# Cast the weights of three stages to bf16 in DRAM ahead of their use, and turn the attention tiles first in the merge

**Trace summary.** How to read it: one execution, slowest core, us unless ns; L and a number is a source line. 1 busy time by engine, 2 the same in 40 slices (tenths; PEclk the granted TensorE clock), 3 DMA queues, 4 the chain that set the end, 5 groups by cost and what they waited for, 6 DMA issues and landing times. The chain is left out here.

```text
span 3426.0 us, 65942 instructions; the slowest of 8 cores (3390.5 to 3426.0 us)
## 1 busy us (share of the span) xinstructions
PE 3025.3 (88%) x21869; PEld 1506.9 (44%) x21869; DVE 1457.9 (43%) x3312; ACT 1307.1 (38%) x2827; POOL 1161.6 (34%) x928
## 2 busy tenths in 40 slices
PE   2699999999989996788883699999589999999999
PEld 1244444444546664344441344444234444444444
DVE  1255555555634443568782366656411111111111
ACT  1154444456669895465552233333010011001100
POOL 1043434343640000454442378888601100110011
PEclk7899999999989998899996799999789999999999
DMA  8936454347743334864446744544493101110111
GB/s 206 168 98 170 148 163 143 118 128 180 198 134 106 122 125 75 258 219 159 147 144 161 165 152 170 199 167 160 123 174 91 44 25 56 62 44 25 56 50 38
DMA packets 229096, 442.89 MB, mean 129 GB/s; under 512 B 20416, under 2 KB 99296, under 8 KB 227744
## 3 DMA queue, kind: packets, MB, share of 16 engines
q1 hardware_dynamic: 192960, 396.07, 35.6%
q0 software_dynamic: 35808, 42.60, 9.1%
HBM read 328.95 MB, written 152.25 MB: 140 GB/s over the span
## 5 line engine op out<-in xcount | busy, mean ns | idle before, releaser
L339 PE MATMUL pP<-ARB,hxT 128*128 128x512 bf16 x1920 | 436.9, 381 | 14.7 <-DVE spare L469 14.7
L339 PE MATMUL pP<-WA,hxT 128*128 128x512 bf16 (+1 forms) x2112 | 385.2, 334 | 42.3 <-DMA WA<-w_in 28.1
L2034 ACT ACTIVATE sgl<-pG 128x512 f32<-128x512 f32 x176 | 105.1, 597 | 775.3 <-PE pG L2009 775.3
L1970 POOL TENSOR_TENSOR xo<-xo,z 128x512 f32<-128x512 f32 x64 | 80.9, 1264 | 865.1 <-DVE z L2052 865.1
L2009 PE MATMUL pG<-hx2T,Wg 128*128 128x512 bf16 x1408 | 336.0, 382 | 36.4 <-DMA Wu<-w_u 36.4
L2046 DVE TENSOR_TENSOR actT<-pU,sgl 128x512 bf16<-128x512 f32 x176 | 121.7, 692 | 527.5 <-PE pU L2014 527.5
L2014 PE MATMUL pU<-hx2T,Wu 128*128 128x512 bf16 x1408 | 334.4, 380 | 0.0
L2025 PE MATMUL pO<-Wd,actT 128*128 128x512 bf16 x1408 | 305.2, 379 | 3.8 <-DMA Wd<-w_d 3.8
L339 PEld LDWEIGHTS pP<-ARB,hxT 128*128 128x128 bf16 x1920 | 184.1, 98 | 234.4 <-issue 26.1
L339 PEld LDWEIGHTS pP<-WA,hxT 128*128 128x128 bf16 x2112 | 173.9, 98 | 238.3 <-issue 57.6
L906 PE MATMUL pMg<-hxTm,W5m 128*128 128x512 bf16 x1024 | 247.1, 385 | 28.3 <-ACT GT L1012 15.3
(11 more groups left out here) (228 smaller groups left out, 5068.1 us busy)
## 6 DMA issues: line engine op xcount, KB each, us to landing
xt<-x SPq DMA_DIRECT2D x96, 512.0 KB, 5.5
ARW<-w_mod SPq DMA_DIRECT2D x12, 2048.0 KB, 10.2
Vr<-VA SPq DMA_DIRECT2D x67, 258.0 KB, 8.5
VA<-VAo SPq DMA_DIRECT2D x66, 258.0 KB, 3.6
SG<-GT SPq DMA_DIRECT2D x32, 512.0 KB, 5.3
HS<-H SPq DMA_DIRECT2D x32, 512.0 KB, 3.1
Ht<-HS SPq DMA_DIRECT2D x32, 512.0 KB, 6.0
sgT<-SG SPq DMA_DIRECT2D x8, 2048.0 KB, 7.9
```

Source lines behind the costliest of these rows:

```text
L339: mm = pe.matmul(bank[:, 0:w], lhsT=hxT[:, T % RING, kc, :], rhs=WA(u.kind)[:, kc, c0:c0 + w], start=(kc == 0), stop=(kc == 7))
L2034: ac.activation(out=sgl[:, q % 3, :], in_=pG[q % 3][:], func=AF.Silu).then_inc(s_sil, 1)
```

**Starting point.**

| what | value |
| --- | --- |
| time, median of 3 runs | 3418.73 us (3416.15 to 3772.91) |
| the profiled execution | 3427.55 us |
| its span, slowest core | 3426.0 us |
| cores, span | 3390.5 to 3426.0 us |
| TensorE busy | 3025.3 us, 88% of the span |
| VectorE, ScalarE, GpSimd busy | 43%, 38%, 34% |
| mean granted TensorE clock, slowest core | 0.950 |
| DMA, hardware queue | 396.07 MB |
| DMA, software queue | 42.60 MB |
| TensorE's wait for the constants at the head of the gate stage | 13.6 us |
| TensorE's wait for Wd in the feed-forward | 3.8 us |
| load of sgT, 2048 KB, issue to landing | 7.9 us median |
| cast load of one half of W, 1024 KB, issue to landing | 45.0 us median |
| GpSimd's time for one issue of such a load | 0.92 us |

**Task.**

```python
def reference(...):
    sh1, sc1, g1, sh2, sc2, g2 = split(silu(c) @ w_mod + b_mod, 6)
    hx = rmsnorm(x, norm1_g) * (1.0 + sc1) + sh1
    hc = rmsnorm(ctx, norm1_g) * (1.0 + sc1c) + sh1c
    px = hx @ w_in      # q_a k_a v_a o_a gates_a q_b k_b v_b merge
    pc = hc @ w_in
    _, st_f, st_b = mlstm_bidir(mlstm_inputs(pc), zero_state)
    hx_a, _, _ = mlstm_bidir(mlstm_inputs(px), (st_f, st_b))
    na_x = neighbourhood_attention(qx_b, kx_b, vx_b, kc_b, vc_b, rpb)
    ha = rmsnorm(hx_a, mlstm_norm_g) * sigmoid(px['o_a'])
    g_a, g_b = split(sigmoid(px['merge']), 2)
    mix_x = (g_a * (ha @ w_a) + g_b * (na_x @ w_b)) @ w_o
    x_new = x + g1 * mix_x
    hx2 = rmsnorm(x_new, norm2_g) * (1.0 + sc2) + sh2
    return x_new + g2 * ((silu(hx2 @ w_g) * (hx2 @ w_u)) @ w_d)
```

**Modification.** GpSimd casts the weights from DRAM to DRAM ahead of use: those of the scan's merge gates (B5m), W5 (B5o) and Wa, Wb and Wo (Ba, Bb, Bo) in 12 pieces paced by the attention's products, those of the feed-forward (Bg, Bu, Bd) in 12 pieces, two in each of the first six groups of the merge. The stages then load the bf16 copies from SyncE's queue, in contiguous pieces; the SBUF tiles are laid out by piece, and the operands are indexed to match. At the head of the merge the attention tiles are loaded first and TensorE turns them, and VectorE copies them, ahead of the output gates and of the norms. The hunks left out change only indices in that way, the list of bank uses (in the same order as TensorE's program) and the pieces of Wd.

```diff
         with nc.Block() as block:
-            @block.gpsimd
-            def pool_prog(po):
-                for c in range(4):
-                    po.dma_start(out=g.W5m[:, :, c * 512:(c + 1) * 512], in_=g.w_in[:, 6176 + c * 512:6688 + c * 512].rearrange("(k p) n -> p k n", p=128)).then_inc(g.s_w5m[c], 16)
-
             @block.sync
...
                 sp.dma_start(out=g.cst[:], in_=g.consts.rearrange("p (a b) -> p a b", a=4)).then_inc(s_cst, 16)
+                for c in range(4):
+                    sp.wait_ge(g.s_b5m[c], 16)
+                    sp.dma_start(out=g.W5m[:, c].rearrange("p k n -> p (k n)"), in_=g.B5m[c]).then_inc(g.s_w5m[c], 16)
                 sp.wait_ge(s_rows, 1)
...
 
+def cast_ffn_weights(g, po, q):
+
+    if q < 8:
+        a, b = FF_PIECES[q // 2]
+        dst, src, sem = ((g.Bg, g.w_g, g.s_bg), (g.Bu, g.w_u, g.s_bu))[q % 2]
+        po.dma_start(out=dst[q // 2].rearrange("p (k n) -> p k n", k=8), in_=src[:, a * 128:b * 128].rearrange("(k p) n -> p k n", p=128)).then_inc(sem[q // 2], 16)
+    else:
+        a, b = FD_PIECES[q - 8]
+        po.dma_start(out=g.Bd[:, a * 1024:b * 1024].rearrange("p (m n) -> p m n", n=1024), in_=g.w_d[a * 128:b * 128, :].rearrange("(m p) n -> p m n", p=128)).then_inc(g.s_bd, 16)
+
+
 UNITS = [[(0, h) for h in range(6)], [(1, h) for h in range(6)], [(0, 6), (0, 7), (1, 6), (1, 7)]]
...
                     for kc in range(8):
-                        mm = pe.matmul(gate_slot(u)[:], lhsT=g.W5m[:, kc, n * 128:(n + 1) * 128], rhs=hxT[:, i % 2, :, kc, :], start=(kc == 0), stop=(kc == 7))
+                        mm = pe.matmul(gate_slot(u)[:], lhsT=g.W5m[:, n // 4, kc, (n % 4) * 128:(n % 4 + 1) * 128], rhs=hxT[:, i % 2, :, kc, :], start=(kc == 0), stop=(kc == 7))
                     mm.then_inc(s_mu, 1)
...
                     po.tensor_tensor(out=BM[:, h], in0=Bias[:, h].unsqueeze(1).to_broadcast([128, 3, 384]), in1=Mk[:, 3:6], op=ALU.add).then_inc(s_bm, 1)
+                kp = lambda v: v.rearrange("(k p) n -> p k n", p=128)
+                pk = lambda v: v.rearrange("p (k n) -> p k n", k=8)
+                for q in range(12):
+                    po.wait_ge(s_pv, 20 + 8 * q)
+                    if q < 4:
+                        po.dma_start(out=pk(g.B5m[q]), in_=kp(g.w_in[:, 6176 + q * 512:6688 + q * 512])).then_inc(g.s_b5m[q], 16)
+                    elif q < 6:
+                        po.dma_start(out=pk(g.B5o[q - 4]), in_=kp(g.w_in[:, 512 * q:512 * q + 512])).then_inc(g.s_b5o, 16)
+                    else:
+                        dst, src = ((g.Ba, g.w_a), (g.Bb, g.w_b), (g.Bo, g.w_o))[(q - 6) // 2]
+                        po.dma_start(out=pk(dst[q % 2]), in_=kp(src[:, (q % 2) * 512:(q % 2 + 1) * 512])).then_inc(g.s_bab, 16)
 
...
         sb = lambda name, shape, dt=F32: ps.enter_context(nc.sbuf_tensor(name, list(shape), dt))
-        W5, Wa, Wb, Wo = [sb(n, [128, 8, 1024], BF16) for n in ("W5", "Wa", "Wb", "Wo")]
+        W5, Wa, Wb, Wo = [sb(n, [128, 2, 8, 512], BF16) for n in ("W5", "Wa", "Wb", "Wo")]
         gA, g1B, scB, shB = [sb(n, [128, 1024]) for n in ("gA", "g1B", "scB", "shB")]
...
             def pool_prog(po):
-                kp = lambda v: v.rearrange("(k p) n -> p k n", p=128)
-                for h in range(2):
-                    po.dma_start(out=W5[:, :, h * 512:(h + 1) * 512], in_=kp(g.w_in[:, 2048 + h * 512:2560 + h * 512])).then_inc(s_w5o[h], 16)
-                for h in range(2):
-                    po.dma_start(out=Wa[:, :, h * 512:(h + 1) * 512], in_=kp(g.w_a[:, h * 512:(h + 1) * 512])).then_inc(s_wa[h], 16)
-                    po.dma_start(out=Wb[:, :, h * 512:(h + 1) * 512], in_=kp(g.w_b[:, h * 512:(h + 1) * 512])).then_inc(s_wb[h], 16)
-                for h in range(2):
-                    po.dma_start(out=Wo[:, :, h * 512:(h + 1) * 512], in_=kp(g.w_o[:, h * 512:(h + 1) * 512])).then_inc(s_wo[h], 16)
-
                 def rstd_h(t):
...
                             shift_x(4 * i - 2 + n // 2)
+                        if i < 6 and n == 6:
+                            cast_ffn_weights(g, po, 2 * i)
                         if i + 1 < NGRP and n in (2, 4):
...
                             rstd_x(4 * i + j // 2 - 1)
+                        if i < 6 and j == 6:
+                            cast_ffn_weights(g, po, 2 * i + 1)
                 for s in (2, 3):
...
 
+                def load_w(W, src, h, sem):
+                    sp.dma_start(out=W[:, h].rearrange("p k n -> p (k n)"), in_=src[h]).then_inc(sem[h], 16)
+
+                load_na(0)
+                load_na(1)
                 load_hx(0)
+                sp.wait_ge(g.s_b5o, 32)
+                load_w(W5, g.B5o, 0, s_w5o)
                 load_h(0)
+                load_w(W5, g.B5o, 1, s_w5o)
                 load_h(1)
...
                     sp.dma_start(out=row[:], in_=g.ROWS[8 * k:8 * k + 8].rearrange("k p -> (k p)").partition_broadcast(128)).then_inc(s_row, 16)
+                load_na(2)
+                load_na(3)
                 load_h(2)
                 load_h(3)
-                load_na(0)
-                load_na(1)
+                sp.wait_ge(g.s_bab, 96)
+                load_w(Wa, g.Ba, 0, s_wa)
+                load_w(Wb, g.Bb, 0, s_wb)
                 load_sg(0)
-                load_na(2)
-                load_na(3)
+                load_w(Wa, g.Ba, 1, s_wa)
+                load_w(Wb, g.Bb, 1, s_wb)
+                for h in range(2):
+                    load_w(Wo, g.Bo, h, s_wo)
                 for i in range(NGRP):
...
 
+                for s in range(4):
+                    turn_tile('na', s)
                 gate_o(0)
...
                 turn_tile('ha', 3)
-                for s in range(4):
-                    turn_tile('na', s)
                 for i in range(NGRP):
...
                         for dc in range(8):
-                            mm = pe.matmul(b[:], lhsT=Wa[:, dc, n * 128:(n + 1) * 128], rhs=haT[:, dc, :], start=(dc == 0), stop=(dc == 7))
+                            mm = pe.matmul(b[:], lhsT=Wa[:, n // 4, dc, (n % 4) * 128:(n % 4 + 1) * 128], rhs=haT[:, dc, :], start=(dc == 0), stop=(dc == 7))
                         mm.then_inc(s_mm, 1)
...
 
+                for s in range(4):
+                    copy_na(s)
                 ve.wait_ge(s_row, 64)
...
                 gate_h(3)
-                for s in range(4):
-                    copy_na(s)
                 for i in range(NGRP):
...
         sb = lambda name, shape, dt=F32: ps.enter_context(nc.sbuf_tensor(name, list(shape), dt))
-        Wg, Wu = sb("Wg", [128, 8, DFF], BF16), sb("Wu", [128, 8, DFF], BF16)
+        Wg, Wu = [[sb("%s%d" % (n, p), [128, 8, (b - a) * 128], BF16) for p, (a, b) in enumerate(FF_PIECES)] for n in ("Wg", "Wu")]
+        cols = lambda m: slice((m - FF_PIECES[piece[m]][0]) * 128, (m - FF_PIECES[piece[m]][0] + 1) * 128)
         Wd = sb("Wd", [128, NFF, 1024], BF16)
...
             def pool_prog(po):
-                for p, (a, b) in enumerate(FF_PIECES):
-                    for W, src in ((Wg, g.w_g), (Wu, g.w_u)):
-                        po.dma_start(out=W[:, :, a * 128:b * 128], in_=src[:, a * 128:b * 128].rearrange("(k p) n -> p k n", p=128)).then_inc(s_wgu[p], 16)
-                for a in (0, 11):
-                    po.dma_start(out=Wd[:, a:a + 11, :], in_=g.w_d[a * 128:(a + 11) * 128, :].rearrange("(m p) n -> p m n", p=128)).then_inc(s_wd, 16)
                 for t in range(32):
...
 
+                def load_piece(p):
+                    sp.wait_ge(g.s_bg[p], 16)
+                    sp.dma_start(out=Wg[p][:].rearrange("p k n -> p (k n)"), in_=g.Bg[p]).then_inc(s_wgu[p], 16)
+                    sp.wait_ge(g.s_bu[p], 16)
+                    sp.dma_start(out=Wu[p][:].rearrange("p k n -> p (k n)"), in_=g.Bu[p]).then_inc(s_wgu[p], 16)
+
                 load_h(0)
+                load_piece(0)
+                load_piece(1)
                 sp.dma_start(out=g2B[:], in_=g.ROWS[24:32].rearrange("k p -> (k p)").partition_broadcast(128)).then_inc(s_row, 16)
+                load_piece(2)
+                load_piece(3)
+                sp.wait_ge(g.s_bd, 64)
+                for a in (0, 11):
+                    sp.dma_start(out=Wd[:, a:a + 11, :].rearrange("p m n -> p (m n)"), in_=g.Bd[:, a * 1024:(a + 11) * 1024]).then_inc(s_wd, 16)
                 load_x(0)
...
     g.SG = dscr("SG", [8, 128, 16 * 512], BF16)
+    g.B5m, g.B5o = dscr("B5m", [4, 128, 4096], BF16), dscr("B5o", [2, 128, 4096], BF16)
+    g.Ba, g.Bb, g.Bo = [dscr(n, [2, 128, 4096], BF16) for n in ("Ba", "Bb", "Bo")]
+    g.Bg, g.Bu = [[dscr("%s%d" % (n, p), [128, 8 * (b - a) * 128], BF16) for p, (a, b) in enumerate(FF_PIECES)] for n in ("Bg", "Bu")]
+    g.Bd = dscr("Bd", [128, NFF * 1024], BF16)
     g.XN, g.ROWS = dscr("XN", [32, 128, 1024], F32), dscr("ROWS", [32, 128], F32)
...
     g.GT = sbm("GT", [128, 32, NT])
+    bridge = Sems(nc, "bridge")
+    g.s_b5m, g.s_b5o, g.s_bab = bridge.ring("b5m_cast", 4), bridge.one("b5o_cast"), bridge.one("babo_cast")
```

(23 more changed lines are left out.)

**After the run.** New time over old: 1.0031, so close to no change.

The changed kernel takes 3427.72 us (median of 8 runs, 3422.86 to 3803.3) against 3419.14 us for the kernel before in the same job: a ratio of 1.0031, 95% interval 1.0019 to 1.0042. It is slower by 0.3%, clear of the measurement's noise; the forecast was 3360 us.

What follows compares the result with a forecast made beforehand. The prediction took TensorE to bound the middle and last stages, idle only at the heads of two stages. It summed 3418.7 - 46 - 24 - 3 + 14 = 3360 us, range 3338 to 3390.

Steps and rivals of the forecast that it cites:

- Cost of the casts: In attention and merge, 12 casts each: row blocks, h and x tiles come later, GpSimd spends issue time; 14 us allowed.
- Merge's head: At the merge's head, bf16 copies bring the first product with Wa from 1936.12 to 1890: 46 us gained.
- Feed-forward: At its head, loads take 8 to 12 us instead of 34, and the Wd wait goes: 24 us gained.
- Gates: In the gates stage, constants came 13.6 us late beside the cast; perhaps 3 us return.
- the way to the other side: Each of 24 casts holds back loads of a TensorE-bound stage 5 us, 120 in all, giving 3466 us; slower had 0.03.

**Why the prediction was wrong.**

The forecast was 3360 us, 59 us faster; measured was 0.3% slower. The direction and the size both missed, mainly through one term, the cost of the casts, which was 46 us too small by the stage medians; the gain at the merge's head was 13 us too large.

- **Cost of the casts, put at 14 us: the step that failed.** No sum stands behind the 14 us. It was argued from average DMA occupancy, 0.32 in the attention and 0.50 in the merge, as "there is room". Measured by stage, the attention went from 347.7 to 396.1 us (48 us) and the merge's body from 488.4 to 500.2 (12 us). That the attention's casts are the main cause is shown. With the feed-forward's weights cast as before and only the attention's casts kept, the kernel took 1.0044 of the time before and the attention 395.9 us. With the attention's casts undone and only the merge's kept, the attention took 346.5 us and the whole 0.9986. With six of the twelve casts left there, the attention took 356.6 us and the whole 0.9952.
- **Why an occupancy of 0.32 was not room.** The attention goes by row blocks of 43.3 us. In each, SyncE issues eight loads of V and behind them four stores of the output tile, and VectorE may write that tile again only when the stores have landed. The V loads run at 100 GB/s with the DMA engines only 0.2 to 0.3 busy, and the last store landed 32.0 us after the first V load was issued, 3.2 us ahead of VectorE's write. With one cast in each row block (six in all) these were 37.2 us and no slack, and the attention grew by 9 us. With two (twelve in all) they were 42.7 us; each of six row blocks took 51.3 us, and the attention grew by 48. Cutting the casts in four pieces each left the attention at 394.1 us, so what they take in sum counts, not the bursts. Issuing the stores ahead of the V loads removed VectorE's 22.4 us of waits for stores but brought 60.2 us of waits for V and an attention of 428.4 us. TensorE lost in two ways: in 280 us of the attention it was busy 249.85 instead of 278.94 us, and at a mean granted clock of 0.96 instead of 1.00, and it did 4595 recorded products instead of 5376.
- **Merge's head, put at 46 us: right in mechanism, 33 measured.** The prediction put the first product with Wa 50 us after the stage's start and let part of the norms, gates and turns overlap with the loads. But the four row vectors that the norms need were issued behind W and landed 26 us after the head's first load, at 1908 us. The chain of norms, gates and turns behind them took another 34 us, 61 in all. Before, the rows landed no earlier (31 us after the head's first load), but W came later still and hid it. With the old order of turns put back TensorE began the output gates 20 us earlier and then waited for the norms, and the head took 67.6 us against 68.9. So the new order of turns is worth nothing that these profiles show.
- **Feed-forward, put at 24 us: right.** Its head gave 14.1 us and its body 11.8, 26 in all. TensorE still waits 17 us at the head for the first pieces. Of the body's 11.8 us, the second gap (3.3 us) and the wait for Wd (3.8 us) are 7. The mean granted clock from the stage's first product to 2600 us was 0.94 before and 0.98 after.
- **Gates, put at 3 us: nothing.** The constants came 13.2 us late against 13.6; the stage takes 58.3 against 57.6 us. With hardware loads of W5m in the place of its cast the wait stayed.
- **Slower by up to 120 us, the way to the other side:** the prediction named it as 5 us for each of 24 casts that hold back a stage's transfers. In the attention this was the true mechanism, at 4 us for each of the twelve on average, the first of a row block costing less than the second, and what came late were the stores behind the loads. The casts in the merge cost 1 to 2 us each (12 us in the changed kernel, 23.5 in the kernel that cast ahead in the merge alone). The range ended at 3390 us and left no place for even half of that.

With the measured terms the stages give 33 + 26 - 1 - 48 - 12 = -2 us, a loss of 2 us; the timed ratio gives 3419.14 x 0.0031 = 11 us lost. The 9 us between are not accounted for. The timed value is that of the slowest core, and in the one profiled execution its merge's body took 508.4 us, 8 more than the median core's. But the slowest cores of the two profiled executions, 3425.8 us after and 3426.0 before, do not show the loss either.

What stays open: why the casts in the merge cost 9 to 24 us, from kernel to kernel. The profile shows the merge's transfers taking longer (h tiles 13.3 us to land against 6.0, hxT 18.2 against 9.3) and VectorE waiting 37.2 us for the stores of hx2T, where none such was listed before. No run took one of these away.

**What to carry to other kernels.**

Before putting background DMA into a stage bound by TensorE, do not read the average DMA share. Take one period of the stage, find each transfer that an engine waits for, and look when it lands and when it is due. The smallest of these slacks, set against what one background transfer adds, says how many the period can host. The time from the last transfer to the next issue is not the slack, as the issue can itself wait for something else. Here the slack was 3.2 us and a cast added 5: one cast per row block cost 9 us in all and two cost 48, and a half dose of the same change made a slower kernel a faster one.

Where loads come due together, reordering them only chooses which one is late. After weights get cheaper, look for small loads (here rows for the norms) that stand behind them.

**What the runs showed of the hardware.**

- A stream can be limited while DMA engines look idle: the V loads moved 100 GB/s at 0.2 to 0.3 busy, while in the merge's head the same queue moved up to 453 GB/s.
- A cast of 1024 KB (bf16) from DRAM to DRAM took 14.9 to 16.5 us to land (medians) in the attention; W's halves then needed 10.4 us from the hardware queue, against 45.0 us as a cast load before.
- Beside the casts the issue itself took longer: SyncE needed 9.4 us to issue four stores of NA in one row block of the attention, against 6.4 before, and 20.1 us for eight V loads in the same order of issue, against 15.8 before. With the stores first, eight V loads took 24 to 31 us. The Trainium skill's "DMA: Bandwidth & Descriptors", section "Issuing engines are not separate DMA queues", says that DMAs of all issuers run on the same 16 DMA engines and interleave; the trace agrees, with these numbers.
